# A hybrid decoder layer with routed experts: DMA queues and score stores of the first stage rearranged

**Profiler page.** How to read it: one execution, slowest core, us unless ns; L and a number is a source line. 1 busy time by engine, 2 the same in 40 slices (tenths; PEclk the granted TensorE clock), 3 DMA queues, 4 the chain that set the end, 5 groups by cost and what they waited for, 6 DMA issues and landing times.

```text
span 2936.2 us, 50353 instructions; the slowest of 8 cores (2913.9 to 2936.2 us)
## 1 busy us (share of the span) xinstructions
PE 2441.4 (83%) x15144; PEld 1319.3 (45%) x15144; DVE 1645.4 (56%) x4918; ACT 920.1 (31%) x1907; POOL 409.8 (14%) x103
## 2 busy tenths in 40 slices
PE   3716444542686999999999999999999999999998
PEld 1403212221343565555555555555555555555543
DVE  4615557664775777566675575765756654331111
ACT  3514224331453333233233332322323323221111
POOL 2010031230200221120220202202102020000000
PEclk8658776776888999999999999999999999999999
DMA  9999999999935886666576676666666666657778
GB/s 179 125 141 142 135 143 138 142 149 135 154 94 193 265 280 207 217 207 216 195 234 210 207 232 201 216 210 203 216 217 204 208 200 205 205 194 216 221 226 272
DMA packets 192512, 569.24 MB, mean 194 GB/s; under 512 B 48352, under 2 KB 53632, under 8 KB 189648
## 3 DMA queue, kind: packets, MB, share of 16 engines
q1 hardware_dynamic: 168816, 488.42, 52.6%
q0 software_dynamic: 23440, 77.60, 22.4%
HBM read 605.25 MB, written 107.48 MB: 243 GB/s over the span
## 4 chain that ended last, share of the span: by engine, by line
PE 68%; DMA 17%; DVE 7%; issue 4%; another core or an unknown queue 2%; ACT 2%; SPq 1%; DVEq 0%; POOL 0%; ACTq 0%; POOLq 0%
PE p_T L783 29%; PE p_O L811 11%; DMA Ss<-s_Sst 10%; PE p_M L811 9%; PE p_T L811 5%; PE p_F L811 4%; PE p_F L738 4%; PE p_O L626 3%; DMA s_UTb<-UTs 2%; DMA s_Sb<-Ss 1%; DMA s_win_b<-win 1%; DMA XTs<-s_XTo 1%; PE p_M L800 1%; PE p_F L559 1%
## 5 line engine op out<-in xcount | busy, mean ns | idle before, releaser
L783 PE MATMUL p_T<-s_XTr,s_UTb 128*128 128x384 bf16 (+3 forms) x6144 | 1023.4, 310 | 18.1 <-DMA s_UTb<-UTs 15.3
L1041 ACT ACTIVATE s_HT<-p_T 128x384 bf16<-128x384 f32 (+3 forms) x768 | 350.8, 457 | 1417.4 <-PE p_T L783 1417.4
L783 PEld LDWEIGHTS p_T<-s_XTr,s_UTb 128*128 128x128 bf16 x6144 | 582.9, 98 | 444.4 <-issue 33.7
L1470 DVE TENSOR_TENSOR s_HT<-s_HT,s_WT 128x128 bf16<-128x128 bf16 (+2 forms) x1024 | 273.5, 288 | 708.9 <-ACT s_HT L1041 708.3
L517 POOL TENSOR_TENSOR s_Ge<-s_iotaf,s_Gd 128x128 f32<-128x128 f32 (+1 forms) x17 | 353.2, 20778 | 1488.2 <-DVE s_Gd L1385 1488.2
L811 PE MATMUL p_O<-s_Vb,s_HT 128*128 128x512 bf16 x1536 | 459.5, 381 | 3.3 <-DVE s_hb L1435 3.3
L811 PE MATMUL p_M<-s_Vb,s_HT 128*128 128x512 bf16 x1280 | 416.8, 379 | 2.5 <-DVE s_hb L1435 2.5
L971 ACT CAST s_WT<-p_F 128x512 bf16<-128x512 f32 x512 | 295.9, 581 | 19.6 <-PE p_F L738 19.1
L811 PE MATMUL p_F<-s_Vb,s_HT 128*128 128x512 bf16 x640 | 242.5, 379 | 2.7 <-DVE s_hb L1435 2.7
L811 PE MATMUL p_T<-s_Vb,s_HT 128*128 128x512 bf16 x640 | 242.6, 379 | 0.0
L738 PE MATMUL p_F<-s_Ab,s_Bb 128*128 128x128 bf16 x2064 | 199.4, 221 | 16.7 <-ACT s_WT L971 9.7
(11 more groups left out here) (187 smaller groups left out, 1968.6 us busy)
## 6 DMA issues: line engine op xcount, KB each, us to landing
s_UTb<-UTs SPq DMA_DIRECT2D x384, 512.0 KB, 5.1
s_Vb<-Vs SPq DMA_DIRECT2D x384, 512.0 KB, 3.8
UTs<-UT POOLq DMA_DIRECT2D x32, 1024.0 KB, 135.6
Vs<-Vv POOLq DMA_DIRECT2D x32, 1024.0 KB, 145.2
Ss<-s_Sst SPq DMA_DIRECT2D x16, 1024.0 KB, 24.2
s_Sb<-Ss SPq DMA_DIRECT2D x64, 256.0 KB, 5.2
s_xt<-xp SPq DMA_DIRECT2D x17, 512.0 KB, 14.4
y_p<-s_ht SPq DMA_DIRECT2D x16, 512.0 KB, 25.8
```

The lines of the kernel that those rows point to most:

```text
L783: mm = pe.matmul(A[:, c0:c1], lhsT=UTb[q % NRP][:, n % 2, dc * 128:(dc + 1) * 128], rhs=XTr[:, dc, base + c0:base + c1], start=(dc == 0), ...
L1041: act.activation(out=HT[n % 3][:, c0:c1], in_=A[:, c0:c1], func=AF.Gelu).then_inc(s["gelu"], 1)
L1470: last = v.tensor_tensor(out=hv, in0=hv, in1=WT[:, s0:s1, n % NCH, :], op=ALU.mult)
```

**Timings so far.**

| | before |
|---|---|
| time, median of 3 | 2932.31 us |
| profiled execution: time / span of the page's core | 2937.75 / 2936.2 us |
| PE, DVE, ACT busy | 83%, 56%, 31% |
| hardware queue, share of 16 DMA engines' span | 52.6% (488.42 MB) |
| software queue (casts), the same | 22.4% (77.60 MB) |
| score stores, issue to landing, median of 16 | 24.2 us |
| chain that ended last: DMA from Sst to Ss | 10% of the span |

**Reference program.**

```
xn = rms_norm(x);  q, k, v, u, gv = split(xn @ w_in)          # 1024 -> 1792
A  = sliding-window attention(rope(norm(q)), rope(norm(k)), v)  # window 128, 8 q / 2 kv heads, sinks
B  = gelu(u) * (tril(w_spatial) @ norm(gelu(gv)) + b)
h  = x + concat(rms_norm(A), rms_norm(B)) @ w_out
n  = rms_norm(h)
s  = (n @ w_query) . sub_keys            # 8 heads x 2 sides x 128 keys = 2048 scores a token
top-16 of each side, top-16 of the pairs -> 128 experts a token, softmax weights g
y  = h + sum g * gelu(expert_u[e] . n) * expert_v[e]            # 16384 experts
```

**Modification.** The token loads (from item 5 on) and the residual stores are issued by ScalarE, in a hardware queue of its own, right behind its square of h. The score tile is stored in two halves, each with its own counter, and each half of the tile waits for its own store. The counter of the XTo stores becomes one for each buffer, so that an XTo tile waits for the last store of that buffer. Scores are read back one period earlier, and ahead of the store of the first half of the next item. The casts of items 3, 4 and 5 no longer wait for xn, and the wait for the cached keys and values stands ahead of the casts of item 2 and no more ahead of those of item 4.

```diff
@@ -356,12 +356,13 @@
                 sp.wait_ge(s["XT"], body_items(i))
-                sp.dma_start(out=XTs[m, :, :, 0:Pn], in_=XTo[i % 2][:, :, 0:Pn]).then_inc(s["XT_st"], 16)
-
-            def store_scores(i):
+                sp.dma_start(out=XTs[m, :, :, 0:Pn], in_=XTo[i % 2][:, :, 0:Pn]).then_inc(s[f"XT_st{i % 2}"], 16)
+
+            def store_scores(i, half):
                 Pn, m = rows(i), sub_of(i)
-                sp.wait_ge(s["R_out"], 4 * body_items(i))
-                sp.dma_start(out=Ss[128 * m:128 * m + Pn, :], in_=Sst[0:Pn, :]).then_inc(s["S_st"], 16)
+                cols = slice(half * 1024, half * 1024 + 1024)
+                sp.wait_ge(s["R_out"], 4 * (i - 1) + 2 * half + 2)
+                sp.dma_start(out=Ss[128 * m:128 * m + Pn, cols], in_=Sst[0:Pn, cols]).then_inc(s["SB_st" if half else "SA_st"], 16)
...
@@ -413,10 +414,6 @@
                     sp.wait_ge(s["h"], 2 * body_items(i))
-                    if i + NX <= LAST:
-                        load_item(i + NX)
-                    ydst = y_s if kind_of(i) == SAMPLE else y_p[128 * sub_of(i):128 * sub_of(i) + 128, :]
-                    sp.dma_start(out=ydst, in_=ht[i % 2][0:rows(i), :]).then_inc(s[f"y_st{i % 2}"], 16)
                 if t == 4:
...
@@ -431,7 +428,8 @@
                     sp.dma_start(out=nv_p, in_=vf[:, :]).then_inc(s["nkp_st"], 16)
-                    sp.wait_ge(s["XT_st"], 16 * (LAST - 2))
+                    sp.wait_ge(s["XT_st0"], 16 * ((LAST - 2) // 2))
+                    sp.wait_ge(s["XT_st1"], 16 * ((LAST - 1) // 2))
                     load_u(0)
...
@@ -448,20 +446,20 @@
                 if 1 <= t - 4:
-                    store_scores(t - 4)
-                if t == SPOS + 2:
+                    store_scores(t - 4, 1)
+                if i <= LAST:
+                    store_xn2(i)
+                if t == SPOS + 1:
                     sp.wait_ge(s["attn"], 2 * body_items(SPOS))
...
                     sp.dma_start(out=codes[:, :], in_=codes_d).then_inc(s["iotai"], 16)
-                    sp.wait_ge(s["S_st"], 16 * (t - 4))
+                if t in (SPOS + 1, 8, 10, 13):
+                    sp.wait_ge(s["SA_st"], 16 * (t - 4))
+                    sp.wait_ge(s["SB_st"], 16 * (t - 4))
                     for u in range(4):
-                        load_scores(0, u)
-                if t in (9, 11, 14):
-                    sp.wait_ge(s["S_st"], 16 * (t - 4))
-                    for u in range(4):
-                        load_scores({9: 1, 11: 2, 14: 3}[t], u)
+                        load_scores({SPOS + 1: 0, 8: 1, 10: 2, 13: 3}[t], u)
                 if i <= LAST:
-                    store_xn2(i)
+                    store_scores(i, 0)
...
@@ -471,8 +469,10 @@
                 if k == 0 and w == 0:
-                    sp.wait_ge(s["S_st"], 16 * (NT + 1))
-                    sp.wait_ge(s["XT_st"], 16 * (NT + 1))
+                    sp.wait_ge(s["SA_st"], 16 * LAST)
+                    sp.wait_ge(s["SB_st"], 16 * LAST)
+                    sp.wait_ge(s["XT_st0"], 16 * (LAST // 2))
+                    sp.wait_ge(s["XT_st1"], 16 * ((LAST + 1) // 2))
                 if k in (0, 2) and w == 0:
...
@@ -525,11 +525,11 @@
             for i in range(1, NT + 1):
-                if 2 <= i < 6:
+                if i == 2:
                     pool.wait_ge(s["xn"], each(i))
...
                     pool.wait_ge(s["xn"], each(i - 2))
-                if i == 4:
+                if i == 2:
                     pool.wait_ge(s["kv_all"], 32)
...
@@ -916,8 +916,8 @@
                 Pn = rows(i)
-                if us[0] == 0 and i >= 2:
-                    act.wait_ge(s["S_st"], 16 * (i - 1))
+                if i >= 2:
+                    act.wait_ge(s["SA_st" if us[0] == 0 else "SB_st"], 16 * (i - 1))
                 for u in us:
...
@@ -962,6 +962,13 @@
                 act.activation(out=sth[0:Pn, :], in_=sth[0:Pn, :], func=AF.Sqrt, scale=1.0 / 1024, bias=epst[0:Pn, 0:1]).then_inc(s["h_rms"], 1)
+                if i + NX <= LAST:
+                    n, sl = i + NX, (i + NX) % NX
+                    r0 = 128 * prompts(n)
+                    act.dma_start(out=xt[sl][:, :], in_=xp[r0:r0 + 128, :]).then_inc(s[f"in_ld{sl}"], 16)
+                    act.dma_start(out=rt[sl][:, :], in_=rtp[r0:r0 + 128, :]).then_inc(s[f"in_ld{sl}"], 16)
+                ydst = y_s if kind_of(i) == SAMPLE else y_p[128 * sub_of(i):128 * sub_of(i) + 128, :]
+                act.dma_start(out=ydst, in_=ht[i % 2][0:Pn, :]).then_inc(s[f"y_st{i % 2}"], 16)
...
@@ -996,8 +1003,10 @@
                     if w == 1:
-                        act.wait_ge(s["S_st"], 16 * (NT + 1))
-                        act.wait_ge(s["XT_st"], 16 * (NT + 1))
+                        act.wait_ge(s["SA_st"], 16 * LAST)
+                        act.wait_ge(s["SB_st"], 16 * LAST)
+                        act.wait_ge(s["XT_st0"], 16 * (LAST // 2))
+                        act.wait_ge(s["XT_st1"], 16 * ((LAST + 1) // 2))
                         act.wait_ge(s["y_st0"], 16 * (NT // 2))
...
@@ -1283,7 +1292,7 @@
                 if i >= 3:
-                    v.wait_ge(s["XT_st"], 16 * (i - 1))
+                    v.wait_ge(s[f"XT_st{i % 2}"], 16 * ((i - 1) // 2))
                     v.wait_ge(s["R_ps"], 4 * (i - 2))
...
                                 in1=nwffn[:, :].unsqueeze(2).to_broadcast([128, 8, Pn]), op=ALU.mult).then_inc(s["XT"], 1)
```

More of the change, by code:

```diff
@@ L322, in build_nc @@
             "consts0", "consts", "early", "win0", "win1", "win2", "win3", "wout", "in_ld0", "in_ld1", "in_ld2", "in_ld3", "y_st0", "y_st1",
-            "wq0", "wq1", "wq2", "wq3", "skT", "wc_ps", "wc_outA", "wc_outD", "R_ps", "R_out", "S_st", "XT_st",
+            "wq0", "wq1", "wq2", "wq3", "skT", "wc_ps", "wc_outA", "wc_outD", "R_ps", "R_out", "SA_st", "SB_st", "XT_st0", "XT_st1",
             "nkp_st", "ks_st", "kv_all", "ngv_st", "kvnew", "pn", "pn_ex", "pt0",
```

**Predicted.** The prediction took the 16 DMA engines as the first stage's limit, capped the gain at 91 us of idle DMA time and took two thirds: 2932 - 65 = 2867 us, with nothing changed from 1000 us on; range 2820 to 2930 us.

**After the run.** The kernel now needs 1.1% less time.

The time goes from 2933.48 to 2900.76 us (medians of the runs on this chip). The ratio is 0.989, with a 95% interval from 0.987 to 0.991: 33 us or 1.1% faster, where 65 us were forecast.

The account below looks back on a forecast made before the run.

Parts of the forecast that it names:

- the 16 DMA engines as the limit of the first stage: First stage, up to about 925 us: DMA engines busy all the time up to 740 us, whatever the compute engines do.
- I take two thirds of it: Two thirds of the 91 us idle DMA time taken as gain, about 65 us; the rest lost to later casts and expert loads.
- The cap of 91 us: Most that can be won: idle DMA time between 740 and 1000 us, 91 us, against waits of up to 240 us.
- casts beside expert loads: After a front that ends early, leftover casts run beside expert loads, which land later; part of the 91 us is lost.
- The way named for no gain: First expert windows: 8 casts held back for cached values delay expert loads; the whole gain is given back, 2940 us.

**Why the prediction was right in direction and wrong in size.**

**What bounds the stage: right.** The prediction took the 16 DMA engines as the limit of the first stage and said that a first stage that ends early leaves weight casts to be done beside the expert loads. This is the main cause of the measured outcome. With the change the last h of the first stage comes at 690 us and no more at 891, 201 us earlier, yet the kernel gets only 33 us faster (ratio 0.989), because the weight casts have to be worked off by DMA engines that are already busy all the time: the last cast lands at 865 us, the first expert matmul comes at 886 us (913 before), and from 725 to 863 us all compute engines stand still. So 27 of the 33 us are there when the expert stage begins. With half of the 64 casts left out, the changed kernel took 2740.4 us (0.930 of the kernel before the change with all its casts) and the kernel before the change 2860.7 us (0.970): where the casts don't fill the DMA engines, the same change is worth about 118 us, and it is worth all of the 114 us by which the last h then comes earlier.

**What moved the first stage: half right.** The prediction named the halves of the score tile, the XTo counters, the own queue for token loads and residual stores, and the casts held back from the cached keys and values. With token loads and residual stores put back on SyncE alone, the last h came at 830 us: without the queue of its own 140 of the 201 us are lost. With the score tile stored whole again, the last h but one came at 669.1 us against 669.3: the halves, which the prediction named first, are worth nothing once that queue is there. The rest of the lead comes early: the decode item's h came at 222 us in place of 268, and within 1 us of that in both of these runs too. Before the change VectorE waited 50.4 us for the cached values, and that wait is gone after it. That fits the change in the casts' waits, but no run undid it, the XTo counters or the earlier reading of scores alone.

**The size: wrong, the step "I take two thirds of it".** The cap of 91 us was the idle DMA time from 740 to 1000 us in the kernel before, and two thirds of it were taken as gain, 65 us; 33 us were measured, about one third. By the same reading, the idle time of that stretch after the change is 0.13 x 50 + 0.40 x 55 + 0.11 x 75 = 37 us, so 54 us were filled. Some of that is lost again from 60 to 130 us, where the DMA share fell from 1.00 to 0.87, since the casts stood waiting for the cached values. The two rows, before and after:

```profile
60.00:130.00 70.00, 45.64 (x315) 27.25 (x313) 46.90 (x97) 38.11 (x70) 2.90 (x5) 0.67 1.00 129
```

```profile
60.00:130.00 70.00, 45.22 (x305) 27.06 (x304) 45.94 (x92) 35.74 (x67) 0.00 (x0) 0.67 0.87 121
```

That takes 0.13 x 70 = 9 us off and leaves 45 us, of which 33 were measured as time; no run accounts for the other 12. Two thirds was too much because the casts kept the DMA engines for longer: the last one was issued 140 us earlier but landed 50 us later than before (865 against 815), only then did the expert stage come to speed, and from 870 to 925 us the DMA engines were idle again for 0.40 x 55 = 22 us. This sum is a reading of shares and was not tested by a run of its own. The forecast gave 0.55 to a gain of over 2% and 0.40 to a change within 2%, which is what came.

**What the prediction did not see, and what turned out to cost little or nothing.** It expected casts beside expert loads, not a full stop. The stop has a visible releaser: the first loads of the expert stage, in pieces of 256 and 32 bytes, held SyncE from 674 to 863 us, and a score store stood behind them, for which ScalarE waited 176 us. But with the stores issued ahead of those loads the ratio to the kernel before was 0.986 (0.983 to 0.988), and with the loads in pieces of 2 KB, where the first expert matmul came 97 us earlier, 0.985 (0.976 to 0.994), against 0.989 (0.987 to 0.991) with the stop. The stop is where the debt of the casts is paid; without it, it is paid in expert steps that wait for their U tiles. By the middle values mending the stop is worth 0.3 to 0.4%; by the interval with the longer pieces a gain of about 1% stays open, and none as well.

**The other side.** The way named for no gain was that 8 casts held back for the cached values push the cast queue into the expert windows until all is given back. The push came and took 168 of the 201 us, but its cause was only in small part the named one: holding casts back left 9 us of DMA time idle. The larger part is that the faster first stage took more of the DMA engines for itself: from 60 to 700 us its hardware queues moved 39.7 MB in place of 28.4, and the queue of the casts 54.4 MB in place of 60.9.

**What to carry to other kernels.**

When the DMA engines are busy for the whole of a stage, take the work of the transfers as the limit, and count a shorter chain of waits only up to the idle DMA time that it can fill, less what the remaining transfers delay behind it. An obvious releaser of a full stop (one late store) is not yet its cause: take away part of the background transfers and see whether the stop goes, before the order of the queue is mended. An own queue for transfers that others wait for shortens their landing beside a long backlog of another queue; here that took 140 us off the first stage and nothing off the time, because the backlog set the end.

**What the runs showed of the hardware.**

- A busy DMA share of 1.00 can stand beside a low GB/s: from 740 to 820 us, with casts for 92% of the engines' time, the row says 118 GB/s, and with expert loads 285 GB/s at a share of 0.89. The row counts a cast by the 1 MB of bf16 that it writes; it reads 2 MB of f32 besides (the page after the change has 605.25 MB read from HBM alone, and 569.25 MB in all packets). By that, as an estimate, the casts' 8.35 MB of that stretch stand for 16.7 MB read too, 313 GB/s read and written together. Whether the engines or the memory behind them set this pace, no run separates.
- Short pieces beside a backlog of casts are slow, and they hold the engine that issues them. An XTr load of 256 KB in pieces of 256 bytes took 7.4 us to land with the casts gone and 83.3 us beside them (medians), and its issue took up to 38.8 us. In pieces of 2 KB a partition, beside the same casts and into another tile, it took 35.4 us, and the issue of four of them 2.37 us.
- A second hardware queue shortened the landing of transfers in both: score stores from 39.6 to 19.5 us, residual stores from 58.1 to 28.9 us, with the kernel's ratio to the one before unchanged (0.989).
